# Stage borders of a two-layer hybrid step: operand tiles split beside the work before them, handed over tile by tile

## The diff under test

- The gate half of the mixer (4 tiles) is placed in operand tiles 4 to 7, and its high and low parts are made between the operations of the last head norms. The gated head tiles go to operand tiles 0 to 3. Weights are read with a turn of four to match, and the first output unit takes the tiles in the order 4 to 7, 0 to 3.
- The barrier between head norms and the recurrent output product is gone. TensorE waits for the last head-norm product (`cn_out`, 36), GpSimd and VectorE for the stores of the states (`state_out`).
- The first unit of both output products waits for its operand tiles one by one.
- In the last output unit of both layers TensorE signals each tile that it is done with (`mix_used`). ScalarE and VectorE then write the MLP's operand parts of tiles 0 to 6 over it during that unit, ahead of the unit's addition; tile 7 follows after it.

```diff
@@ -1060,13 +1060,21 @@
                 for k in range(n // KV + 2):
                     values_step(n, k)
             mlp_start(pe, "pe")
-            pe.wait_ge(S["mix_h"], 2 * KT)
-            pe.wait_ge(S["mix_l"], 2 * KT)
-            units(pe, FIRST["att_out"], U_ATT_OUT, 2, unit(KT, xh, xl, CUTS352))
+
+            def mixed(row):
+                pe.wait_ge(S["mix_h"], KT + row + 1)
+                pe.wait_ge(S["mix_l"], KT + row + 1)
+
+            at_u = FIRST["att_out"]
+            unit(KT, xh, xl, CUTS352, mixed)(at_u, 0)
+            unit(KT, xh, xl, CUTS352)(at_u + 1, 0)
+            units(pe, at_u + 2, U_ATT_OUT - 4, 2, unit(KT, xh, xl, CUTS352))
+            unit(KT, xh, xl, CUTS352)(at_u + 6, 0)
+            unit(KT, xh, xl, CUTS352, used=S["mix_used"])(at_u + 7, 0)
...
@@ -1264,7 +1272,7 @@
-            units(act, FIRST["att_out"], U_ATT_OUT, 2, square_unit(2, FIRST["att_out"]))
+            output_squares(2, FIRST["att_out"], 1)
...
@@ -1736,7 +1744,7 @@
-            end_phase(pool, "pool")
+            pool.wait_ge(S["state_out"], 16 * 6)
...
@@ -1821,22 +1829,25 @@
                 pe.wait_ge(set_free, j + 2)
                 norm_sum(n, 3 - 3 * (j % 2))
 
-            def unit(kts, hi, lo, cuts, ready=None, between=None):
+            def unit(kts, hi, lo, cuts, ready=None, between=None, order=None, turn=0, used=None):
 
                 def body(j, off):
                     pe.wait_ge(w_split, j + off + 3)
                     pe.wait_ge(set_free, j + off + 1)
                     passes = ((w_hi, hi), (w_hi, lo), (w_lo, hi))
-                    for k in range(kts):
+                    for k, row in enumerate(order or range(kts)):
                         if ready:
-                            ready(k)
+                            ready(row)
+                        wk = (row + turn) % kts
                         for p, (w, r) in enumerate(passes):
                             for t, (c0, n) in enumerate(cuts):
-                                mm = pe.matmul(ps[:, 3 * (j % 2) + t, 0:n], w[:, j % 2, k * P:(k + 1) * P],
-                                               r[:, k, c0:c0 + n], start=(k == 0 and p == 0),
+                                mm = pe.matmul(ps[:, 3 * (j % 2) + t, 0:n], w[:, j % 2, wk * P:(wk + 1) * P],
+                                               r[:, row, c0:c0 + n], start=(k == 0 and p == 0),
                                                stop=(k == kts - 1 and p == 2))
                         if k == kts - 1:
                             mm.then_inc(mm_out, 1)
+                        elif used:
+                            mm.then_inc(used, 1)
                         elif between:
                             between(k)
                 return body
...
@@ -2122,10 +2133,18 @@
                     mm = pe.matmul(quad(4 + b % 4)[:, h, :], kdm[0:w, b, h, :], dn["vn"][0:w, h, :], start=True, stop=True)
                 mm.then_inc(S["pe_ds"], 1)
             head_norms(1, 8, (0, 1, 2, 3))
-            end_phase(pe, "pe")
-            pe.wait_ge(S["mix_h"], KT)
-            pe.wait_ge(S["mix_l"], KT)
-            units(pe, FIRST["rec_out"], U_REC_OUT, 2, unit(KT, xh, xl, CUTS352))
+            pe.wait_ge(S["cn_out"], 36)
+
+            def mixed(row):
+                pe.wait_ge(S["mix_h"], (row - RT) % KT + 1)
+                pe.wait_ge(S["mix_l"], (row - RT) % KT + 1)
+
+            at_u = FIRST["rec_out"]
+            unit(KT, xh, xl, CUTS352, mixed, order=[4, 5, 6, 7, 0, 1, 2, 3], turn=RT)(at_u, 0)
+            unit(KT, xh, xl, CUTS352, turn=RT)(at_u + 1, 0)
+            units(pe, at_u + 2, U_REC_OUT - 4, 2, unit(KT, xh, xl, CUTS352, turn=RT))
+            unit(KT, xh, xl, CUTS352, turn=RT)(at_u + 6, 0)
+            unit(KT, xh, xl, CUTS352, turn=RT, used=S["mix_used"])(at_u + 7, 0)
...
@@ -2263,11 +2282,9 @@
                 act.wait_ge(S["rs_mm"], t + 1)
                 act.activation(rstd[:, c0:c0 + n], ps[:, 6 + t % 2, 0:n], ACT.Copy).then_inc(S["rs_out"], 1)
 
-            def split_hi(n, gain):
-
-                for k in range(KT):
-                    act.activation(xh[:, k, :], x[:, k, :], ACT.Copy, scale=prm[:, gain + k:gain + k + 1])\
-                        .then_inc(S["xh_ready"], 1)
+            def first_high(k, gain):
+                act.activation(xh[:, k, :], x[:, k, :], ACT.Copy, scale=prm[:, gain + k:gain + k + 1])\
+                    .then_inc(S["xh_ready"], 1)
 
             def square(n, k, par, xk):
...
@@ -2410,11 +2427,16 @@
             act.dma_start(O["h_s"][0], hT_rows[1:, :]).then_inc(S["state_out"], 16)
             end_phase(act, "act")
 
+            def gate_high(m):
+                act.activation(xh[:, RT + m, :], gate[:, m, :], ACT.Copy).then_inc(S["mix_h"], 1)
+
             def head_norms(batch, tiles, mean):
 
                 for n, tile in enumerate(tiles):
                     act.activation(sq8[:, n, :], tile, ACT.Square).then_inc(S["cn_sq"], 1)
                 for t, (c0, w) in enumerate(CUTS352):
+                    if batch:
+                        gate_high(t)
...
@@ -2523,24 +2545,29 @@
 
             act.wait_ge(S["o_st"], QB + 1)
             head_norms(1, [qkvz[:, n, :] for n in range(DN_H)], 1.0 / DK)
+            gate_high(RT - 1)
             act.wait_ge(S["cn_bc"], 36)
             act.dma_start(x[:, 0:4, :], x_spill[:, 0:4, :]).then_inc(S["x_back0"], 16)
-            act.wait_ge(S["state_out"], 16 * 6)
-            end_phase(act, "act")
-            for m in range(RT):
-                act.activation(xh[:, m, :], gate[:, m, :], ACT.Copy).then_inc(S["mix_h"], 1)
             for m in range(DN_H):
-                act.activation(xh[:, RT + m, :], qkvz[:, 12 + m, :], ACT.Copy).then_inc(S["mix_h"], 1)
-            act.wait_ge(S["mix_h"], KT)
+                act.wait_ge(S["cn_out"], 36 + m + 1)
+                act.activation(xh[:, m, :], qkvz[:, 12 + m, :], ACT.Copy).then_inc(S["mix_h"], 1)
             act.wait_ge(S["mix_l"], KT)
             act.dma_start(x[:, 4:8, :], x_spill[:, 4:8, :]).then_inc(S["x_back1"], 16)
-            units(act, FIRST["rec_out"], U_REC_OUT, 2, square_unit(0, FIRST["rec_out"]))
+
+            def output_squares(n, first, l):
+                units(act, first, KT - 2, 2, square_unit(n, first))
+                square_unit(n, first)(first + KT - 2, 0)
+                for k in range(KT - 1):
+                    act.wait_ge(S["mix_used"], (KT - 1) * l + k + 1)
+                    first_high(k, R_MLP0 + 8 * l)
+                square_unit(n, first)(first + KT - 1, 0)
+                first_high(KT - 1, R_MLP0 + 8 * l)
+
+            output_squares(0, FIRST["rec_out"], 0)
 
             def mlp(l, next_gain):
                 n_mlp = SHARED_N[("mlp", l)]
                 first = FIRST[f"mlp{l}"]
-                act.wait_ge(mm_out, first + 2)
-                split_hi(n_mlp, R_MLP0 + 8 * l)
                 norm_root(n_mlp)
 
                 def chunk(c, last):
...
@@ -2853,10 +2880,15 @@
                 plain_unit(J_Z + m, qkvz[:, 12 + m, :])
             end_phase(dve, "dve")
 
+            def gate_low(m):
+                dve.wait_ge(S["mix_h"], m + 1)
+                dve.tensor_tensor(xl[:, RT + m, :], gate[:, m, :], xh[:, RT + m, :].bitcast(F32), ALU.subtract)\
+                    .then_inc(S["mix_l"], 1)
+
             def head_norms(batch, n0, tiles, factors):
                 for t, (c0, w) in enumerate(CUTS352):
                     dve.wait_ge(S["cn_sqrt"], 3 * batch + t + 1)
-                    dve.reciprocal(norm_rows[:, c0:c0 + w], norm_rows[:, c0:c0 + w]).then_inc(S["cn_rec"], 1)
+                    dve.reciprocal(norm_rows[:, c0:c0 + w], norm_rows[:, c0:c0 + w]).then_inc(S["cn_rec_w_tok"], 1)
                 for t, (c0, w) in enumerate(CUTS352):
                     for n, tile in enumerate(tiles):
                         q = 3 * n0 + t * len(tiles) + n
@@ -2864,6 +2896,8 @@
                         dst = tile[:, c0:c0 + w]
                         dve.scalar_tensor_tensor(dst, dst, factors[n], ps[:, 3 + q % 5, 0:w], ALU.mult, ALU.mult)\
                             .then_inc(S["cn_out"], 1)
+                        if batch and (q - 3 * n0) % 3 == 2:
+                            gate_low((q - 3 * n0) // 3)
 
             head_norms(0, 0, [qkvz[:, n, :] for n in range(8)], [DK ** -0.5 if n < 4 else 1.0 for n in range(8)])
             end_phase(dve, "dve")
@@ -3032,15 +3066,25 @@
                                                     quad(4 + b % 4)[:, h, :], ALU.mult, ALU.add)
                 last.then_inc(S["s0_out"], 1)
             head_norms(1, 8, [qkvz[:, n, :] for n in range(DN_H)], [prm[:, R_DN:R_DN + 1]] * DN_H)
+            def gated(n):
+                dve.wait_ge(S["silu_z"], n + 1)
+                dve.tensor_tensor(qkvz[:, 12 + n, :], qkvz[:, n, :], qkvz[:, 12 + n, :], ALU.mult).then_inc(S["cn_out"], 1)
+
+            def gated_low(n):
+                dve.wait_ge(S["mix_h"], RT + n + 1)
```

(57 more changed lines are left out.)

## What the kernel has to compute

```python
def mlp(x, w_up, w_down):
    h = jax.nn.relu(x @ w_up)
    return (h * h) @ w_down
...
    rg_y = (h * jax.nn.gelu(gate.astype(jnp.float32))).astype(xn.dtype)
...
    o = rmsnorm(o, dn_w) * jax.nn.silu(z.astype(jnp.float32).reshape(B, T, DN_HEADS, DN_DV))
    dn_y = o.reshape(B, T, DN_VD).astype(xn.dtype)
    y = jnp.concatenate([rg_y, dn_y], axis=-1) @ w_out
...
        xp = xp + yp
        xs = xs + ys
        xp = xp + mlp(rmsnorm(xp, norm_mlp[layer]), w_up[layer], w_down[layer])
        xs = xs + mlp(rmsnorm(xs, norm_mlp[layer]), w_up[layer], w_down[layer])
```

## Baseline

| what | value |
| --- | --- |
| time, median of 3 runs | 3055.61 us (3053.91 to 3056.26) |
| profiled execution | 3056.26 us, span 3054.5 us |
| TensorE matmul (PE) busy | 2826.5 us, 93% |
| TensorE weight load (PEld) busy | 2619.6 us, 86% |
| VectorE (DVE) busy | 1705.3 us, 56% |
| GpSimd (POOL) busy | 1310.3 us, 43% |
| ScalarE (ACT) busy | 992.1 us, 32% |
| mean granted TensorE clock | 0.953 |

### Profiler output for the unedited kernel

The page is one execution under the profiler, slowest core; times in us unless marked ns, Lnnn a source line. Parts: engine busy times, 40 slices in busy tenths (PEclk is TensorE's granted clock), DMA queues, the critical chain, the costliest instruction groups (busy, mean ns, idle before and its releaser), DMA issues.

```text
span 3054.5 us, 48556 instructions
## 1 busy us (share of the span) xinstructions
PE 2826.5 (93%) x18239; PEld 2619.6 (86%) x18239; DVE 1705.3 (56%) x2449; ACT 992.1 (32%) x1837; POOL 1310.3 (43%) x1097
## 2 busy tenths in 40 slices
PE   7899899996999999999987996989798999999998
PEld 7889869985999999999985894654498999999997
DVE  4667356645465545555586886444336455555545
ACT  4343323321132222223234665333303222232224
POOL 2424222202355555665451231446433556655554
PEclk9999989977999999999999996899899999999999
DMA  4112110002111111111131122310110111111111
GB/s 162 42 28 63 31 28 1 1 21 95 41 36 49 42 55 52 44 48 41 49 105 48 28 56 87 110 44 1 71 41 28 56 55 45 45 41 48 41 56 71
DMA packets 203475, 153.33 MB, mean 50 GB/s; under 512 B 20235, under 2 KB 199108, under 8 KB 202393
## 3 DMA queue, kind: packets, MB, share of 16 engines
q1 hardware_dynamic: 190128, 120.12, 13.6%
q10 hardware_dynamic: 13212, 31.38, 2.9%
HBM read 133.46 MB, written 18.01 MB: 50 GB/s over the span
## 4 chain that ended last, share of the span: by engine, by line
PE 77%; DVE 7%; ACT 5%; issue 4%; POOL 4%; SPq 1%; ACTq 1%; DVEq 0%; DMA 0%; POOLq 0%
PE ps L1835 45%; PE ps L2179 14%; PE ps L940 2%; POOL lo_raw L1672 2%; PE ps L2003 1%; POOL w_lo L1685 1%; PE ps L1988 1%; PE ps L907 1%; PE ps L2007 1%; PE ps L1913 1%; POOL pr L757 1%; DVE part_raw L3088 1%; PE ps L1903 1%; SPq L708 1%; DVE hid L3078 1%
## 5 line engine op out<-in xcount | busy, mean ns | idle before, releaser
L1835 PE MATMUL ps<-xh,w_hi 128*128 128x352 f32 x2904 | 639.4, 328 | 71.4 <-DVE xl L3043 23.4
L1645 POOL TENSOR_TENSOR w_hi<-w_raw,ones 128x1024 fp32r<-128x1024 f32 x122 | 241.0, 1976 | 932.1 <-PE ps L1835 760.3
L1835 PE MATMUL ps<-xl,w_hi 128*128 128x352 f32 x2904 | 629.3, 325 | 0.0
L1835 PE MATMUL ps<-xh,w_lo 128*128 128x352 f32 x2904 | 629.2, 324 | 0.0
L1835 PEld LDWEIGHTS ps<-xh,w_hi 128*128 128x128 f32 x2904 | 498.9, 191 | 80.5 <-issue 58.3
L1835 PEld LDWEIGHTS ps<-xh,w_lo 128*128 128x128 f32 x2904 | 502.0, 189 | 0.0
L1835 PEld LDWEIGHTS ps<-xl,w_hi 128*128 128x128 f32 x2904 | 497.4, 189 | 0.0
L3107 DVE TENSOR_TENSOR x<-x,ps 128x528 f32<-128x528 f32 x512 | 351.6, 701 | 222.5 <-PE ps L2179 221.0
L2179 PE MATMUL ps<-part_h,w_hi 128*128 128x264 f32 x1536 | 315.2, 286 | 24.3 <-POOL w_lo L1685 13.2
L1648 POOL TENSOR_TENSOR w_lo<-w_raw,w_hi 128x1024 fp32r<-128x1024 f32 x122 | 311.0, 2549 | 9.6
L2179 PE MATMUL ps<-part_h,w_lo 128*128 128x264 f32 x1536 | 311.1, 284 | 0.0
(11 more groups left out here) (430 smaller groups left out, 4320.3 us busy)
## 6 DMA issues: line engine op xcount, KB each, us to landing
w_raw<-in_w_up SPq DMA_DIRECT2D x64, 512.0 KB, 4.0
w_raw<-in_w_down SPq DMA_DIRECT2D x64, 512.0 KB, 3.4
w_raw<-in_w_in_rec SPq DMA_DIRECT2D x22, 512.0 KB, 3.9
x_spill<-x ACTq DMA_DIRECT2D x2, 4224.0 KB, 12.8
x<-x_spill ACTq DMA_DIRECT2D x4, 2112.0 KB, 8.1
w_raw<-in_w_in_att SPq DMA_DIRECT2D x16, 512.0 KB, 3.8
kpg<-in_cache_k SPq DMA_DIRECT2D x64, 128.0 KB, 2.1
vpg<-in_cache_v SPq DMA_DIRECT2D x64, 128.0 KB, 2.0
```

The source lines that it names most:

```text
L1645: pool.tensor_tensor(w_hi[:, j % 2, 0:n], w_raw[:, j % 2, 0:n], ones[:, 0:1].to_broadcast([P, n]), ALU.mult).then_inc(w_hi_done, 1)
L1835: mm = pe.matmul(ps[:, 3 * (j % 2) + t, 0:n], w[:, j % 2, k * P:(k + 1) * P], r[:, k, c0:c0 + n], start=(k == 0 and p == 0), stop=(k == kt ...
```

## Timing with the edit

The edit saved 1.5% of the run time.

The changed kernel takes 3010.18 us in the median (3006.3 to 3016.38, 4 runs) against 3055.94 us (3053.91 to 3059.99, 4 runs): a ratio of 0.9849, 95% interval 0.9836 to 0.9862, or 46 us less. The forecast was 3012 us, and its range, 3003 to 3024 us, holds it. The profiled execution took 3013.35 us, with a span of 3011.6 us and a mean granted clock of 0.958.

A forecast was written before the change was run, and what follows sets the result against it. The prediction took TensorE, 93% busy, to bound the kernel. Savings of 17 us (recurrent border), 18 us (MLP starts) and 8 us (attention border) sum to 43 us: 3055.6 - 43 = 3012 us, range 3003 to 3024.

The forecast's parts named there:

- MLP starts: At both MLP starts, 6.9 us idle and 2.6 us low clock go; twice 9.5, less 1 us: 18 us saved.
- The step that carried it: At all four borders, TensorE time saved moves the end one for one, since the products behind run back to back.
- The two small terms: At the MLP starts: 1 us lost to a late eighth tile, and 2.6 us low clock saved per first unit.
- Attention border: Before the attention output product, TensorE starts after the first of eight low parts (9.44 us together): 8 us saved.
- Recurrent border: Before the recurrent output product, the 23.4 us wait shrinks to 6 us: 17 us saved.
- The mis-sized term: At the recurrent border, three interleaved gate parts delay the last head-norm product by 4 to 9 us, taken as 6.
- The strongest other side: Late state store, mutual slowing of splits and gate parts, held-up evictions cancel the borders' gains: about 3064 us; slower 0.02.

## Review

### Why the prediction was right

**The main cause.** TensorE had the same work before and after (2826.5 and 2827.6 us busy); the 46 us are time that it stood idle at four stage borders (some 43 us), and a smaller part that it ran at the low clock behind the two MLP borders (4.4 us). In the traces the recurrent border gives 20.7 us, the two MLP starts 9.5 and 8.8 us, and the attention border 8.5 us, less 0.8 us in the unit behind: 46.6 us in all. The forecast summed 17 + 18 + 8 = 43 us. That the spans of the two profiled executions differ by 42.9 us is in part luck: the recurrent border gave 3.7 us more than forecast, and 3.7 us in stretches that were not changed went the other way. The medians of the timed runs differ by 46 us. The step that carried it, that time saved on TensorE at a border moves the end one for one, held: the 634 us that follow the first MLP start are the same in both traces.

**MLP starts: right in mechanism and size.** I expected to save 6.9 us of idle time and 2.6 us of low clock per layer, 19 us for both, less 1 us for a late eighth tile; the traces show 18.3 us. The two small terms were off and nearly cancel: the tile was not late, and the low clock cost 2.5 us at the first start but only 1.9 us at the second. With the handover alone undone, so that ScalarE and VectorE make all eight tiles after the last output unit, the kernel took 3025.03 us; each layer's stretch from the first output matmul to the norm mean grew by 9.7 and 9.3 us, and the MLP's first unit took 14.31 us again, where the changed kernel runs it within one unbroken piece of nine units, 107.7 / 9 = 12.0 us each with the slow start of the first included. No tile came late: TensorE was busy for 94.87 of 94.91 us.

**Attention border: right, with the place of the gain confirmed.** I expected seven eighths of 9.44 us; the start came 8.5 us sooner and the first unit took 0.8 us longer, as it ran at the low clock for longer (a mean granted clock of 0.82, 0.88 before): 7.7 us net. With the first unit of both products made to wait for all operand parts, the kernel took 3030.21 us, 20 us more than the changed kernel: 10.8 us at the recurrent border and 8.2 us here. These waits by tile, a few lines of code, are worth nearly half of the change.

**Recurrent border: right in direction, the term too small.** I expected 17 us and 20.7 came. The mis-sized term is the delay that the interleaved gate parts put on the last head-norm product: I took 6 us of a range of 3 x 1.2 to 3 x 2.9, and it was 2.1 us. The last product ended 21.5 us after the first head square before and 23.6 us in the changed kernel; with the low parts of the gate moved behind the products it ended after 21.9 us, so that the three parts in between cost 1.7 us together. I had added the parts' durations to a chain that VectorE did not fill: between the last products of the kernel before it waited 0.59 us at a time for TensorE's broadcasts, and in the changed kernel, behind each gate part of 1.25 us, three products run in 1.55 us without such a wait. I had also feared GpSimd's splits beside them; only one of the four parts was slowed by one (1.93 us in place of 1.25), because the stores of the states had landed by 691.9 us and the first split pair ran beside the reciprocals. With the splits held back the last product ended 0.7 us sooner.

**What in this border earns the gain.** Of the 20.7 us the waits by tile are 10.8: with TensorE waiting for all parts again it started that much later. The other 9.9 us came with the gate's parts made early and the barrier gone, and no run parts these two. The trace of the kernel before shows what is in them. The barrier's own synchronisation was next to nothing: VectorE's last gated product ended at 708.55 us, and ScalarE's first high part began at 708.62. But the barrier also held GpSimd's weight splits, so that two split pairs ran from 708.94 to 720.3 us, beside the low parts of the four gate tiles. Those took 11.64 us; the low parts of the four head tiles behind them, of the same shape, took 4.75 us:

```profile
708.94 1.89 POOL L1645 TENSOR_TENSOR w_hi<-w_raw,ones 128x1024 fp32r<-128x1024 f32 x1 [73.56 <-DVEq L379]
...
710.91 3.25 POOL L1648 TENSOR_TENSOR w_lo<-w_raw,w_hi 128x1024 fp32r<-128x1024 f32 x1
...
721.37 4.75 DVE L3043 TENSOR_TENSOR xl<-qkvz,xh 128x1056 fp32r<-128x1056 f32 x4
```

So some 6.9 us of the wait before was this collision, which the barrier had put on the path. In the changed kernel it matters again, and for a second reason: with GpSimd's splits alone held until the last head-norm product, the first matmul came 7.9 us later and the first addition 7.4 us later. Once TensorE can start at once, the weight split is the next thing that it waits for. The placement of the gate's low parts between the head-norm products earns nothing: with all four put behind them the first addition came 38.2 us after the first head square, against 38.3. TensorE needs only the first of the four to begin, and takes 2.6 us for each tile at the low clock it starts at, twice what VectorE takes to make one. That taking the gate tiles first is what makes this possible is not shown: a kernel with the old order of tiles was not tried.

**The strongest other side** was a late store with splits and gate parts slowing each other, and low parts in the last output units holding up the additions behind them. The first hardly happened in the changed kernel, but the run with held splits shows that the mechanism exists: there the split pair took 8.2 us in place of 4.3. The second did happen, without a cost: the last output unit ended at about 803 us and its addition, behind seven low parts, began at 807.19 us, but TensorE was in the MLP's first unit and waited for nothing.

**What timings of a few us can't show here.** Between the norm mean of the first MLP and the attention border nothing was changed, but that stretch took 1347.0 us before, 1349.4 in the changed kernel and 1343.5 with the handover undone. With GpSimd's splits held back, a kernel that has the handover, it took 1345.6 us, so the handover is not what makes it longer. The difference lies in the sparse attention, where TensorE pauses often and the granted clock differs from execution to execution. Three windows of the stretch show it; the columns are the window, its length, the busy time of TensorE, weight loads, VectorE, ScalarE and GpSimd with their instructions, the granted clock, the DMA share and GB/s. Before:

```profile
845.57:1480.00 634.43, 625.54 (x4429) 622.65 (x4430) 339.73 (x412) 165.01 (x326) 355.15 (x366) 1.00 0.16 47
...
1865.00:2040.00 175.00, 152.87 (x865) 99.07 (x864) 79.57 (x222) 62.95 (x182) 68.09 (x56) 0.84 0.30 87
2040.00:2192.59 152.59, 132.74 (x500) 69.39 (x499) 61.40 (x101) 58.15 (x106) 88.61 (x36) 0.97 0.05 14
```

The changed kernel:

```profile
816.56:1451.00 634.44, 625.52 (x4429) 622.63 (x4430) 339.68 (x412) 164.98 (x326) 355.13 (x366) 1.00 0.16 47
...
1836.00:2011.00 175.00, 154.56 (x839) 101.22 (x840) 79.17 (x219) 63.06 (x180) 68.08 (x56) 0.81 0.30 87
2011.00:2165.95 154.95, 134.81 (x509) 71.46 (x515) 61.30 (x101) 58.15 (x107) 88.61 (x36) 0.97 0.05 14
```

The MLP ahead of it agrees to 0.01 us. In the same 175 us of attention TensorE got through 865 matmuls at a granted clock of 0.84 before and 839 at 0.81 in the changed kernel, and the window behind is 2.4 us longer. Some matmul records can be missing from a trace, so the counts are rough; the windows' lengths are not. So parts worth 10 us or less were judged by the length of their own window and not by the total time. That the clock sets this scatter is read from these rows and was not tested by itself.

### What to carry to other kernels

At a stage border let the engine that bounds the kernel wait for its operands tile by tile; that is cheap and was worth some 20 of 46 us here. Putting the tiles that can be made early first goes with it, but what that order is worth was not measured. If the next stage's operands overwrite the last one's, let the bounding engine signal each tile that it has read for the last time, and refill it during the last unit; that was worth 9 us per border. Before taking a barrier out or leaving it in, look for what it holds back on each engine, prefetch work above all, and add interleaved work to a chain only after subtracting the gaps that it fills.

### What the runs showed of the hardware

- VectorE and GpSimd held each other up when both had operations with two SBUF inputs. With the splits held back, GpSimd's `w_hi` took 4.86 us instead of 1.89 while VectorE ran three such operations of 1.2 us in a row, and then VectorE's took 2.89 and 3.39 us instead of 1.25. The Trainium skill, page "SBUF — State Buffer", section "SBUF: two separate sides", says that the shared port pair is an exclusive lock for a whole instruction, between a GpSimd operation that reads SBUF and a VectorE operation that has two SBUF inputs or runs in a 2-port mode; these rows agree. A reciprocal reads one tile, and the trace shows no contention beside it: the split pair took 1.89 and 2.36 us there, its undisturbed times, and the three reciprocals took 6.77 us with the splits beside them and 6.77 us with the splits held back.
- TensorE began the first unit behind each border with idle time at the lower of its two clock levels (1.2 GHz). At the attention border of the changed kernel the granted clock was 1.00 in the 5 us up to 2165 us, behind it lay an idle time of 4.3 us, and in the first 2.5 us of the output product the clock was 0.50: three matmuls of a pass took 1.08 us, and 0.65 us once it had risen. Ahead of the recurrent output product it was 0.50 already in the last 2 us of the head norms. Without an idle border, at the MLP starts, the granted clock stayed at 1.00.
